# Expert weights on a ring of four equal buffers in place of three buffers named by role

**Trace summary.** One profiled execution on the slowest core, in us unless ns is written; L12 is line 12 of the kernel. 1 busy time (PEld: TensorE's weight loads), 2 busy tenths in 40 slices (PEclk: granted clock), 3 DMA queues, 4 the chain that ended last, 5 costly groups with the idle time before them and its releaser, 6 DMA issues.

```text
span 2238.3 us, 30881 instructions
## 1 busy us (share of the span) xinstructions
PE 2014.4 (90%) x12070; PEld 1447.9 (65%) x12070; DVE 1229.2 (55%) x2175; ACT 729.5 (33%) x1316; POOL 167.2 (7%) x155
## 2 busy tenths in 40 slices
PE   7989889879998778969998999999989988998997
PEld 4776433327785323326886788888867776777896
DVE  3474411134473212147466686666667876877676
ACT  3452201014552101124324311121165437654332
POOL 2001100001002000015422100000100000000000
PEclk9999999989998999988999999999999998999999
DMA  7589699975597899952221332232222342324552
GB/s 237 179 287 337 262 409 405 371 300 177 197 364 260 333 393 402 364 193 76 76 76 76 107 119 102 87 113 76 84 76 90 109 151 94 132 108 165 198 188 95
DMA packets 151921, 440.23 MB, mean 197 GB/s; under 512 B 10369, under 2 KB 12849, under 8 KB 143457
## 3 DMA queue, kind: packets, MB, share of 16 engines
q1 hardware_dynamic: 142704, 412.72, 49.3%
q0 software_dynamic: 8352, 22.39, 3.5%
q10 hardware_dynamic: 720, 3.15, 0.3%
HBM read 534.52 MB, written 1.21 MB: 239 GB/s over the span
## 4 chain that ended last, share of the span: by engine, by line
PE 40%; DVE 7%; ACT 4%; DVEq 2%; issue 1%; DMA 1%; ACTq 0%; POOL 0%; SPq 0%; POOLq 0%
PE bank L2117 22%; PE bank L2208 12%; PE bank L2259 4%; PE bank L2486 2%; DVE ARENA L3253 1%; ACT ARENA L2775 1%; PE bank L2122 1%; ACT ARENA L2768 0%; DVEq L2869 0%; ACT UT L2546 0%; ACTq L2549 0%; DMA W<-in_ffn_w 0%; DVE XA L2870 0%; DVEq L3255 0%; ACT ARENA L2523 0%
## 5 line engine op out<-in xcount | busy, mean ns | idle before, releaser
L2559 ACT ACTIVATE WPH<-W 128x1024 fp32r<-128x1024 f32 x128 | 135.5, 1063 | 379.5 <-PE bank L2117 198.1
L2117 PE MATMUL bank<-UH,WPH 128*128 128x512 f32 (+1 forms) x512 | 174.0, 340 | 6.8 <-DVE UL L2877 2.9
L2117 PE MATMUL bank<-UL,WPH 128*128 128x512 f32 (+1 forms) x512 | 172.7, 337 | 0.0
L2117 PE MATMUL bank<-UH,WPL 128*128 128x512 f32 (+1 forms) x512 | 172.7, 337 | 0.0
L2915 DVE TENSOR_TENSOR WPL<-W,WPH 128x1024 fp32r<-128x1024 f32 x128 | 153.4, 1219 | 17.9 <-ACT WPH L2559 17.9
L2208 PE MATMUL bank<-WPH,MHH 128*128 128x512 f32 x384 | 149.8, 390 | 0.0
L2208 PE MATMUL bank<-WPL,MHH 128*128 128x512 f32 x384 | 149.5, 389 | 0.0
L2208 PE MATMUL bank<-WPH,MHL 128*128 128x512 f32 x384 | 149.4, 389 | 0.0
L1431 DVE TENSOR_TENSOR H<-SG,bank 128x256 f32<-128x256 f32 x24 | 10.1, 421 | 235.9 <-ACT SG L1012 235.9
L2117 PE MATMUL bank<-ARENA 128*128 128x64 f32 (+4 forms) x528 | 105.7, 358 | 24.0 <-DVEq L3293 7.6
L710 PE MATMUL bank<-WC,H 128*32 128x512 f32 x768 | 93.7, 631 | 28.7 <-DMA WC<-in_expert_w_down 25.5
(11 more groups left out here) (460 smaller groups left out, 4266.8 us busy)
## 6 DMA issues: line engine op xcount, KB each, us to landing
WC<-in_expert_w_down SPq DMA_DIRECT2D x32, 2048.0 KB
W<-in_ffn_w SPq DMA_DIRECT2D x64, 1024.0 KB, 6.6
W<-in_ada_w SPq DMA_DIRECT2D x32, 1024.0 KB, 7.2
WA<-in_expert_w_gate SPq DMA_DIRECT2D x16, 2048.0 KB
WA<-in_expert_w_up SPq DMA_DIRECT2D x16, 2048.0 KB
W<-in_expert_w_gate SPq DMA_DIRECT2D x16, 2048.0 KB
W<-in_expert_w_up SPq DMA_DIRECT2D x16, 2048.0 KB
WC<-in_expert_w_down ACTq DMA_DIRECT2D x32, 1024.0 KB
```

The source lines that it names most:

```text
L2117: return nc.tensor.matmul(bank[r.bank(key)][0:rows, cols[0]:cols[1]], lhs, rhs, start=start, stop=stop)
L2559: nc.scalar.activation(piece_view(WPH, q), piece_src(i, q), ACT.Copy).then_inc(hi_done, 1)
```

**Timings so far.**

| what | us |
|---|---|
| median of 3 runs | 2242.04 |
| the three runs | 2239.93, 2242.04, 2246.36 |
| span of the profiled execution | 2238.3 |
| TensorE matmuls busy in the span | 2014.4 (90%) |
| VectorE busy | 1229.2 (55%) |
| ScalarE busy | 729.5 (33%) |
| GpSimd busy | 167.2 (7%) |

**Task.**

```python
def hier_moe(x, rg_w, rg_b, re_w, re_b, w_gate, w_up, w_down):      # 256 tokens, D = 1024
    ...                       # group of 8 experts by argmax, top 2 in the group, softmax weights -> gate
    for g in range(N_GROUPS):                                       # 4 groups of 8 experts, hidden width 256
        h = jax.nn.silu(jnp.einsum('td,edf->tef', t, w_gate[g])) * jnp.einsum('td,edf->tef', t, w_up[g])
        y = y + jnp.einsum('tef,efd->td', h * gate[:, g, :, None], w_down[g])
...
for l in range(DEPTH):                                              # DEPTH = 2
    mix = hybrid_mixer(x, ...)
    x = layer_norm(DEEPNORM_ALPHA * x + mix, ln1_g[l], ln1_b[l])
    moe = hier_moe(x, ...)
    x = layer_norm(DEEPNORM_ALPHA * x + moe, ln2_g[l], ln2_b[l])
...                           # the second block: two mixers and two feed-forward layers, with context rows ctx_2
```

**Change tried.** Pieces are numbered in the order of use and piece i goes to buffer i mod 4. Buffers 0 and 1 are new tiles, buffer 2 is `W`, and buffer 3 is put together from the rows of `XA` that held the second block's context (one expert's share) and from `EX`, which lies over the transposed rows, masks, router weights and other tables (three experts' shares). An overflow quad's pieces go to the buffers of the main quad of the same step. What was overlaid is brought back: masks and a cleared bias tile in the second layer, the context rows at the end of the block. `W` comes free after the second half of the last gate and up, where it came free after the first half. The diff below is cut to its core.

```diff
@@ -45,6 +45,31 @@
 TURN_OF = {q: n for n, q in enumerate(q for step in STEPS_E for q in step if q is not None)}
 GATHER_IN = {0: 4, 1: 1, 3: 2, 4: 5, 5: 3}
 GATHERS = [0] + list(GATHER_IN.values())
+
+RING = 4
+OVERFLOW_OF = dict((a, o) for a, o in STEPS_E if o is not None)
+
+
+def plan_ring():
+
+    fills = [[] for _ in range(RING)]
+    for i in range(3 * MQ):
+        q, k = divmod(i, 3)
+        split = 2 if i % RING == RING - 1 else 1
+        fills[i % RING].append(((q, k), 16 * (2 if k == 2 else 2 * split)))
+        if q in OVERFLOW_OF:
+            fills[i % RING].append(((OVERFLOW_OF[q], k), 16 * (4 if k == 2 else 8)))
+    at = {}
+    for slot, made in enumerate(fills):
+        total = 0
+        for n, (key, incs) in enumerate(made):
+            total += incs
+            at[key] = (slot, n, total)
+    return at, [len(made) for made in fills], [sum(x for _, x in made) for made in fills]
+
+
+DENSE_LANDS = DEPTH * 16 * (N_IN + 3)
+PIECE_AT, RING_USES, RING_LANDS = plan_ring()
 MC_IOTA, MC_LT, MC_ONE, MC_E32, MC_OVR, MC_THR, MC_J, MC_PAIR, MC_PQ = 0, 256, 384, 512, 544, 576, 584, 600, 606
 MC_COLS = 618
 
...
@@ -217,24 +242,26 @@
         ident, tab = c["ident"], c["tab"]
         bank = c["banks"]
         WD, WDL = W, WLO
+        with ExitStack() as low:
+            EX = low.enter_context(nc.sbuf_tensor("EX", [P, 3, 2 * D], F32))
         XT = sb("XT", [P, KT, SEQ])
         MASK = sb("MASK", [P, 4, 3 * P])
-        RW = sb("RW", [P, KT, NROUT])
-        RB = sb("RB", [P, NROUT])
         GN = sb("GN", [P, QR + KVR])
         MX = sb("MX", [P, 12, 4])
         SM = sb("SM", [P, 12, 4])
+        M8 = sb("M8", [P, 32])
+        ABIAS = sb("ABIAS", [P, 12, P])
+        RW = sb("RW", [P, KT, NROUT])
+        DW = sb("DW", [P, 224])[:, 0:3 * TT * 12].rearrange("p (a t g h) -> p a t g h", a=3, t=TT, g=3)
+        M8 = M8[:, 0:8]
+        RB = sb("RB", [P, NROUT])
         ST = sb("ST", [P, 64])
-        M8 = sb("M8", [P, 8])
-        DW = sb("DW", [P, 3, TT, 3, 4])
         RT = sb("RT", [P, 6, TT, NROUT])
         BN = sb("BN", [P, TT, 2, 6])
         MV = sb("MV", [P, TT, 2])
         LN = sb("LN", [P, 2, D])
         RC = sb("RC", [P, MC_COLS])
         OVI = sb("OVI", [1, 32], I32)
-        ABIAS = sb("ABIAS", [P, 12, P])
-
 
         place[0] = ExitStack()
         U = sb("U", [P, TT, IN_COLS])
...
@@ -270,12 +297,25 @@
         XH = sb("XH", [P, TT, KT, P], F32R)
         XL = sb("XL", [P, TT, KT, P], F32R)
         XG = [sb(f"XG{s}", [P, KT, PAIR]) for s in range(2)]
-        WA = [W[:].rearrange("p s k n -> p (s k n)").rearrange("p (g u k f) -> p g u k f", g=4, u=2, k=4), sb("WA1", [P, 4, 2, 4, EH])]
-        WC = sb("WC", [P, 4, 2, D])
+        WQ = [sb(f"WQ{s}", [P, 4, 2 * D]) for s in range(2)]
+        whole = [WQ[0], WQ[1], W[:].rearrange("p s k n -> p (s k n)").rearrange("p (g x) -> p g x", g=4)]
+        first_of_last = XA[:, TT:4, :].rearrange("p t n -> p (t n)").unsqueeze(1)
+
+        def ring(slot, g0, g1):
+
+            if slot < RING - 1:
+                return whole[slot][:, g0:g1]
+            return first_of_last if g0 == 0 else EX[:, g0 - 1:g1 - 1]
+
+        def half_of(slot, g0, g1):
+            return ring(slot, g0, g1).rearrange("p g (u k f) -> p g u k f", u=2, k=4)
+
+        def down_of(slot, g0, g1):
+            return ring(slot, g0, g1).rearrange("p g (f n) -> p g f n", f=2)
+
         M12 = sb("M12", [P, 2, TT, NEXP])
         OV = sb("OV", [P, 4, NEXP])
         RS = sb("RS", [P, 2, TT, NEXP])
-        RSEL = sb("RSEL", [P, 2, TT, NEXP])
         SLOT = sb("SLOT", [P, 2, TT])
         SLOTP = sb("SLOTP", [P, PAIRS, 2 * TT])
         IDF = sb("IDF", [1, 32])
...
@@ -338,12 +377,25 @@
         up_w = io["expert_w_up"].rearrange("l g e (p k) f -> (l g e) p k f", p=P)
         down_w = io["expert_w_down"].rearrange("l g e (p k) n -> (l g e) p k n", p=P)
 
-        def piece(what, part, first, g0, g1):
+        def piece(slot, what, part, first, g0, g1):
 
             if what == 2:
-                return down_w[bass.ds(first, g1 - g0)].rearrange("e p k n -> p e k n"), WC[:, g0:g1]
+                return down_w[bass.ds(first, g1 - g0)].rearrange("e p k n -> p e k n"), down_of(slot, g0, g1)
             src = (gate_w, up_w)[part][bass.ds(first, g1 - g0), :, 4 * what:4 * what + 4, :]
-            return src.rearrange("e p k f -> p e k f"), WA[what][:, g0:g1, part]
+            return src.rearrange("e p k f -> p e k f"), half_of(slot, g0, g1)[:, :, part]
+
+        def parts_of(slot, k):
+
+            if slot == RING - 1:
+                cuts = [(0, 1), (1, 4)]
+            else:
+                cuts = [(0, 2), (2, 4)] if k == 2 else [(0, 4)]
+            return [(part, g0, g1) for part in range(1 if k == 2 else 2) for g0, g1 in cuts]
+
+        def await_used(eng, l, key, before):
+
+            slot, n, _ = PIECE_AT[key]
+            eng.wait_ge(used[slot], l * RING_USES[slot] + n + (1 if before else 2))
 
         def one(ap):
             return ap.rearrange("o p k n -> (o p) k n")
...
@@ -393,7 +445,7 @@
                     if n >= 2:
                         r.filled(sp, last_use[n - 2], l)
                     else:
-                        sp.wait_ge(used[0], l * QUADS + 1)
+                        sp.wait_ge(used[2], l * RING_USES[2] + 1)
                     for half in range(2):
                         src, dst = chunk_src(l, n, half)
                         sp.dma_start(dst, src).then_inc(w_in[n % 2], 16)
...
@@ -411,26 +463,23 @@
                         sp.dma_start(dst, src).then_inc(w_in[n % 2], 16)
                 sp.wait_ge(o_ready, l + 1)
 
-                def load(q, k):
-
-                    sp.wait_ge(used[k], l * QUADS + (TURN_OF[q] + 1))
-                    for part in range(2):
-                        g0, g1 = (2 * part, 2 * part + 2) if k == 2 else (0, 4)
-                        src, dst = piece(k, part, l * NEXP + (4 * q + g0), g0, g1)
-                        sp.dma_start(dst, src).then_inc(landed[k], 16)
-
-                load(0, 1)
-                load(0, 2)
-                r.filled(sp, ("mix", 1, 1), l)
-                load(0, 0)
-                for q in range(1, MQ):
-                    for k in range(3):
-                        load(q, k)
-            sp.wait_ge(used[0], DEPTH * QUADS + 1)
+                for i in range(3 * MQ):
+                    q, k = divmod(i, 3)
+                    if i == 2:
+                        r.filled(sp, ("mix", 1, 1), l)
+                    if i == 3:
+                        r.filled(sp, ("rout", 1), l)
+                    await_used(sp, l, (q, k), True)
+                    for part, g0, g1 in parts_of(i % RING, k):
+                        src, dst = piece(i % RING, k, part, l * NEXP + (4 * q + g0), g0, g1)
+                        sp.dma_start(dst, src).then_inc(landed[i % RING], 16)
+            sp.wait_ge(used[2], DEPTH * RING_USES[2] + 1)
             for n, key in enumerate(list(after)[0:SLOTS]):
                 for half in range(2):
                     sp.dma_start(W[:, n, 4 * half:4 * half + 4, 0:after[key].width],
                                  after[key].src[:, 4 * half:4 * half + 4, :]).then_inc(next_landed[n], 16)
+            sp.wait_ge(used[RING - 1], DEPTH * RING_USES[RING - 1] + 1)
+            sp.dma_start(XA[:, TT:4, :], io["ctx_2"][0].rearrange("(t p) n -> p t n", p=P)).then_inc(w_in[1], 16)
 
         @block.gpsimd
         def _(pool):
...
@@ -441,11 +490,13 @@
             pool.wait_ge(w_in[1], 32)
             pool.dma_start(MASK[:], io["masks"]).then_inc(mask_in, 16)
             pool.dma_start(RC[:], io["route"]).then_inc(mask_in, 16)
-            pool.dma_start(XA[:, 2:4, :], io["ctx_2"][0].rearrange("(t p) n -> p t n", p=P)).then_inc(ctx_in, 16)
             for l in range(DEPTH):
                 lay = bass.ds(l, 1)
                 pool.wait_ge(w_in[1], l * 16 * NCH + 32)
                 pool.wait_ge(x_ready, 2 * TT * l + TT)
+                if l:
+                    nc.gpsimd.memset(ABIAS[:], 0.0).then_inc(abias_zero, 1)
+                    pool.wait_ge(abias_zero, 2)
                 for j in range(4):
                     pool.dma_start(ABIAS[32 * j:32 * j + 2],
                                    io["ada_b_2"].rearrange("l (n j x) -> l j n x", j=4, x=P)[lay, j].partition_broadcast(2).rearrange("p o n x -> p (o n) x")
...
@@ -462,6 +513,8 @@
                                io["router_expert_b"].rearrange("l g e -> l (g e)")[lay, :].partition_broadcast(P)).then_inc(consts_in, 16)
                 for n, name in enumerate(("ln1_g", "ln1_b")):
                     pool.dma_start(LN[:, n, :].unsqueeze(1), io[name][lay, :].partition_broadcast(P)).then_inc(ln_in, 16)
+                if l:
+                    pool.dma_start(MASK[:], io["masks"]).then_inc(mask_in, 16)
                 pool.wait_ge(arow, l + 1)
                 for j in range(4):
```

(52 more changed lines are left out.)

**Effect.** The kernel now needs 1.3% less time.

| | us |
|---|---|
| before, median of 4 runs | 2240.98 |
| changed, median of 4 runs (2208.94 to 2220.45) | 2210.71 |
| ratio, 95% interval | 0.9867 (0.985 to 0.9884) |
| span of the profiled execution, before and changed | 2238.3 and 2208.8 |

A forecast was written before the change was run, and what follows sets the result against it. TensorE and the weight queue were taken to limit the expert stages in turn, TensorE alone after the change. 40 us of waits and 2 us from the clock, 42 us in all, gave 2200 us, range 2188 to 2222 us.

The forecast's parts named there:

- 40 us of the 47.3 us of waits come back: Expert stages of both first-block layers: of TensorE's 47.3 us of waits for expert weights, 40 us were expected back.
- 2 us from the clock: Around the waits for expert weights, where TensorE's clock had fallen to 0.83: 2 us expected back.
- What is added is small and has long slack: Masks and a clear in layer 1 and the later context rows: claimed small, with long slack.
- The later release of `W`: Both layers: W freed one 3.8 us half product later might delay the next weights; kernel could end at 2250 us; slower 0.04.
- If the head start alone counts, 20 us come back: Fourth piece issued when the router's product ends, 10 us of queue time per layer: alone 20 us back, 2222 us.
- TensorE becomes the limit: Expert stages: 200 us of loading after the first release, under some 215 us that TensorE needs without waits.

**Why the prediction was right, and where its sum was off.**

**The cause of the gain.** The kernel went from 2240.98 to 2210.71 us because the weight queue may run a fourth piece ahead of TensorE. With that taken back, by a wait that lets no load start until the piece three before it is used, and with all else of the change left in, the kernel took 2255.3 us (the kernel before, timed beside it, 2244.1 us). Depth alone, without the early start of the fourth piece, brings this to 2224.4 us, 30.9 us less: while TensorE works through an overflow quad (one that holds the tokens that had no room in the main quads), the queue now loads on, at 380 GB/s in a window where it fell to 59 GB/s without the depth. Issuing the fourth piece already at the router's product brings the rest, 0.48% or some 11 us. The direction, and TensorE's waits for expert weights as the source, were right.

That the time lay in the predicted range, 10.7 us above the forecast, owes something to luck. Of the forecast gain of 42 us, waits for expert weights gave 24.3 us where 40 us were expected, partly because the rearrangement, put at nothing, cost 11 us; matmul time fell by 7.7 us where 2 us were put down for the clock, and so one miss made up for part of the other.

**"40 us of the 47.3 us of waits come back": too much.** By their rows the waits before the change fall into three kinds. 27.0 us were for main quads, which a deeper ring can hide; they fell to 3.3 us. 14.6 us were for the overflow weights of the one crowded expert in layer 1, which are issued only when the main quad's product has freed the buffer, and are needed by the next product or the one after it; they are 14.0 us. Seven waits of 0.81 us, 5.7 us in all, were at overflow quads whose loads are skipped, and are unchanged. With the transfers of the crowded expert left out the kernel before took 12.5 us less and the changed kernel some 13 us less: the cost stands apart from the ring. The queue's own row shows that one expert is all that ScalarE's queue moved, 3.15 MB for gate, up and down:

```profile
q10 hardware_dynamic: 720, 3.15, 0.4%
```

So 24.3 us of waits came back (27.0 - 3.3 + 14.6 - 14.0). The 14 us could have been read from the rows of the kernel before, by asking which product each wait stood at, and which engine had issued the load.

The crowded expert's 1 MB of down weights took 10.4 us from issue to product (763.99 to 774.38 us), in a window whose DMA share was 1.00 and with 8.4 MB of main weights issued by SyncE from 755.31 us on; the 1 MB of context rows, issued 5.6 us behind the first weights of the next block on SyncE's own queue, landed 6.8 us after their issue. Behind all of SyncE's loads the down weights would have come at about 778 us, by an estimate from 9.4 MB at that window's 413 GB/s. The Trainium skill, in "DMA: Bandwidth & Descriptors", section "Issuing engines are not separate DMA queues", says that DMAs issued by different engines run on the same DMA engines and interleave; the trace agrees, in that a load on ScalarE's queue was held up by those on SyncE's, though not by the whole of them.

**"2 us from the clock": not settled.** TensorE's matmuls took 2006.7 us in all, against 2014.4 us for as many before, 7.7 us less, and 6.3 us of that lies in layer 0's expert stage (204.5 to 198.1 us, granted clock 0.96 to 0.99). That is more than was put down, but the kernel before took only 199.4 us for the matmuls of that stage in another execution, in which nothing of layer 0 differed, so one execution of each doesn't size it. Where a long wait remains the loss is still to be seen: after the 10.50 us wait a down product took 5.59 us against 3.64 us for the one before the wait, in a window with a granted clock of 0.74, that is partly at 1.2 instead of 2.4 GHz.

**"What is added is small and has long slack": wrong.** The arrangement without its depth and its head start cost 11 us (ratio 1.0054, 1.0039 to 1.007). Part of it is shown: in layer 1's attention the masks' load and the clear of the bias tile pushed GpSimd's loads towards the third chunk of projection weights, which ScalarE could use 10.7 us after its issue instead of 8.3 us, and TensorE waited for it: 2.0 us in the changed kernel, 3.9 us in the one without depth and head start, and not at all with the clear done earlier and the masks loaded later (TensorE busy for 20.00 us of 20 there, against 17.98 us). The later release of `W`, which had been named as what could make the kernel slower, shows no cost: it stayed as it is in the run with the masks loaded later, and the part after the first block took 1245.9 us against 1246.1 us before.

The rest of the 11 us lies in the expert stages, some 8 us in the kernel without depth and head start, where TensorE's waits for expert weights are 54.0 us against 47.3 us; its cause is open. One trace of it: in windows of 20 us in which the queue was busy throughout, the loads into the four buffers ran at 409 to 415 GB/s, and those of the kernel before at 417 to 424 GB/s. The kernel without depth and head start shows it too (407 to 418 GB/s in such windows), and the kernel before with the overflow transfers left out doesn't (421 to 424 GB/s), so it goes with the rearrangement and not with the queue's running ahead. By an estimate from these rates the 84 MB loaded in a layer after the first release take some 4 us longer, which is the size of the loss; no run changed the rate alone, so that stays a guess.

**The sum, put right.** For the profiled executions: TensorE's idle time fell by 21.8 us (24.3 us less in waits for expert weights, 2.5 us more elsewhere, most of that the wait for the third chunk), and its matmul time by 7.7 us. Together that is 29.5 us, the difference of the spans (2238.3 to 2208.8 us).

**"If the head start alone counts, 20 us come back": wrong.** With the head start and three buffers' depth the kernel took 2247.1 us, slower than before the change (ratio 1.0019, 1.0009 to 1.0029). Against the same kernel without the head start, 2255.3 us, it gives 8.2 us in two layers, not 20. The queue that is ahead stops at the next buffer that an overflow quad still holds (59 GB/s from 284 to 289 us of that run), but with four buffers' depth, where it doesn't stop there, the head start gave hardly more, 10.8 us; so this stop isn't shown to be what keeps it small.

**"TensorE becomes the limit": half right.** Waits for main weights fell to 3.3 us, but the queue ran at 402 to 415 GB/s through nearly all of layer 0's stage. Neither has room to spare; 10 us less lead in the queue (the fourth piece issued only when the first product had freed its buffer) cost layer 0 8.8 us (223.9 to 232.7 us from the issue that the first freed buffer allows to layer 1's first transpose).

**What to carry to other kernels.**

Before the sum of waits at a group of products is credited to more buffering, split it by who issues the awaited load and by what allows the issue: loads that wait for the consumer's own release on demand gain nothing from a ring that runs ahead. The head start was worth about the same here with the depth and without it (10.8 and 8.2 us); where one step holds its buffers for two rounds it is the depth that lets the queue work through that step, and it was worth 30.9 us. And a tile that is overlaid has to come back: the reload's place in time should be chosen against the transfers that the next stage waits for, not only by its own deadline.

**What was not expected of the hardware.**

- Conditional loads that are skipped still held the product that waits for them for 0.81 us, four times in a layer when no overflow expert was fetched; 0.64 us of it was ScalarE issuing the four skipped loads.
- The loads into the four buffers ran some 2% slower when the queue was busy throughout (409 to 415 against 417 to 424 GB/s). The pieces have the same size, but every fourth is split into transfers of unequal size. The cause is open.
- A 2.0 us wait of TensorE was followed by matmuls of 0.63 us against 0.39 us, at a granted clock of 0.59 for some 4 us, so that a short wait cost more than its length.
